# A 13-row V ring, U slots released by twos, three index buffers, and a landing wait ahead of each gather

### Which function is being tuned?

```python
def _peer(h, w_peer_q, peer_sub_keys, peer_u, peer_v):
    q = (h @ w_peer_q).reshape(B, S, PEER_HEADS, 2, PEER_HALF)
    s = jnp.einsum('bshcd,hcnd->bshcn', q, peer_sub_keys)
    top_s, top_i = lax.top_k(s, PEER_TOPK)
    cand = top_s[..., 0, :, None] + top_s[..., 1, None, :]      # 16 x 16 sums
    cand_idx = top_i[..., 0, :, None] * PEER_N_KEYS + top_i[..., 1, None, :]
    best_s, best_pos = lax.top_k(cand, PEER_TOPK)
    expert_idx = jnp.take_along_axis(cand_idx, best_pos, axis=-1)
    g = jax.nn.softmax(best_s, axis=-1)
    ...
    u = peer_u[ib]
    a = jax.nn.gelu(jnp.einsum('td,ted->te', hb, u))
    return jnp.einsum('te,ted->td', gb * a, peer_v[ib])

x = _layernorm(ALPHA * x + (1 + gt2) * p) * ln2_g + ln2_b
```

### What was edited?

V rows from the third group on go round through 13 slots (the 8 old ones and 5 rows of `ln1` and `cond`, behind a wait until these are out of use); U slots are taken again two by two as the dot products get done; `idx` has three parts; and before each gather GpSimd waits until the gather issued four earlier has landed (`row_landed`, `IN_FLIGHT = 4`). The order of the gathers is the same. The readers of the V rows (TensorE's products, shown, and VectorE's few rows at the end) index the new slots and semaphores.

```diff
@@ -64,6 +64,12 @@
 GT1, SH2, SC2, GT2 = range(4)
 LN_G, LN_B = 0, 1
 UROW, VROW, ROWS = 4, 12, 16
+IN_FLIGHT = 4
+VROWS_LATER = GROUP + 5
+V_ROWS = 2 * PAIRS * GROUP
+V_SLOT = [j % GROUP if j < 2 * GROUP else (j - GROUP) % VROWS_LATER for j in range(V_ROWS)]
+V_TURN = [V_SLOT[:j].count(V_SLOT[j]) for j in range(V_ROWS)]
+V_BEFORE = [max((i for i in range(j) if V_SLOT[i] == V_SLOT[j]), default=-1) for j in range(V_ROWS)]
@@ -154,7 +160,7 @@
         acol = small[:, 2822:2838].rearrange("p (a k) -> p a k", a=2)
         gcol = small[:, 2838:2854].rearrange("p (a k) -> p a k", a=2)
         wts = small[:, 2854:2870].rearrange("p (a k) -> p a k", a=2)
-        idx = small[:, 2870:2902].bitcast(U32)
+        idx = small[:, 2870:2918].bitcast(U32)
         def row(first, e):
             r = (first + e) % ROWS
@@ -162,6 +168,8 @@
         u_ring = [row(UROW, e) for e in range(GROUP)]
         v_ring = [row(VROW, e) for e in range(GROUP)]
+        v_ring += [ln1[:, 0, :], ln1[:, 1, :], cond[:, GT1, :], cond[:, SH2, :], cond[:, SC2, :]]
         def slot(b):
             return ring[:, SLOT[b] * KC * BLK:(SLOT[b] + 1) * KC * BLK]
@@ -194,7 +202,7 @@
         ln2_in = sem("ln2_in")
         wpq_in = [sem(f"wpq_in{i}") for i in range(2)]
         u_in = [sem(f"u_in{i}") for i in range(GROUP)]
-        v_in = [sem(f"v_in{i}") for i in range(GROUP)]
+        v_in = [sem(f"v_in{i}") for i in range(VROWS_LATER)]
         out_stored = sem("out_stored")
         consts = sem("consts")
@@ -343,31 +351,52 @@
             nc.gpsimd.affine_select(out=spat_nat, in_=spat_nat, compare_op=ALU.is_ge, fill=0.0, base=0,
                                     pattern=[[0, HEADS], [-1, P]], channel_multiplier=1).then_inc(spat_masked, 1)
-            def gather_pair(i, a):
-                p = 2 * i + a
-                def gather(table, dst, e, k, landed):
-                    nc.gpsimd.indirect_dma_start(
-                        out=dst[e], out_offset=None, in_=table[0],
-                        in_offset=bass.IndirectOffsetOnAxis(ap=idx[:, k:k + 1], axis=0)).then_inc(landed[e], 16)
-                pool.wait_ge(idx_ready, p + 1)
-                for g in range(2):
-                    n = 2 * p + g
-                    first = a * TOPK + g * GROUP
-                    pool.wait_ge(dots_done, GROUP * n + GROUP)
-                    for e in range(GROUP):
-                        gather(peer_u, u_ring, e, first + e, u_in)
-                    for e in range(GROUP):
-                        if e % 2 == 0:
-                            pool.wait_ge(v_used, GROUP * n + e + 2)
-                        gather(peer_v, v_ring, e, first + e, v_in)
-            for i in range(0, PAIRS // 2):
-                gather_pair(i, 0)
-                gather_pair(i, 1)
+            def gather(table, dst, n, e, landed):
+                p = n // 2
+                k = p % 3 * TOPK + n % 2 * GROUP + e
+                nc.gpsimd.indirect_dma_start(
+                    out=dst, out_offset=None, in_=table[0],
+                    in_offset=bass.IndirectOffsetOnAxis(ap=idx[:, k:k + 1], axis=0)).then_inc(landed, 16)
+            def u_row(n, e):
+                if e == 0 and n % 2 == 0:
+                    pool.wait_ge(idx_ready, n // 2 + 1)
+                if n == 0:
+                    if e == 0:
+                        pool.wait_ge(dots_done, GROUP)
+                elif e % 2 == 0:
+                    pool.wait_ge(dots_done, GROUP * n + e + 2)
+                gather(peer_u, u_ring[e], n, e, u_in[e])
+            def v_row(n, e):
+                j = GROUP * n + e
+                if e % 2 == 0:
+                    before = max(V_BEFORE[j], V_BEFORE[j + 1])
+                    pool.wait_ge(v_used, GROUP + max(before + 1, 0))
+                if j == 2 * GROUP:
+                    pool.wait_ge(h2_ready, 2 * TILES)
+                gather(peer_v, v_ring[V_SLOT[j]], n, e, v_in[V_SLOT[j]])
+            def row_landed(m):
+                n, kind, e = m // (2 * GROUP), m // GROUP % 2, m % GROUP
+                j = GROUP * n + e
+                if kind:
+                    pool.wait_ge(v_in[V_SLOT[j]], 16 * (V_TURN[j] + 1))
+                else:
+                    pool.wait_ge(u_in[e], 16 * (n + 1))
+            for n in range(2 * PAIRS):
+                for e in range(GROUP):
+                    if 2 * GROUP * n + e >= IN_FLIGHT:
+                        row_landed(2 * GROUP * n + e - IN_FLIGHT)
+                    u_row(n, e)
+                for e in range(GROUP):
+                    row_landed(2 * GROUP * n + GROUP + e - IN_FLIGHT)
+                    v_row(n, e)
         @block.scalar
@@ -807,10 +836,10 @@
                                      .broadcast_to([P, 2, TOPK, TOPK]), ALU.mult))
                 step(V.tensor_reduce(sel, oh, AX_X, ALU.add))
                 assert step.n == TOPK_STEPS, step.n
-                if not (isinstance(p, int) and p == 0):
-                    dve.wait_ge(v_used, p * TOPK - TOPK + GROUP)
-                V.scalar_tensor_tensor(out=idx[:, a * TOPK:(a + 1) * TOPK], in0=sel[:, 0:TOPK], scalar=float(NKEYS),
+                if p >= 3:
+                    dve.wait_ge(v_used, GROUP + (p - 2) * TOPK)
+                V.scalar_tensor_tensor(out=idx[:, p % 3 * TOPK:(p % 3 + 1) * TOPK], in0=sel[:, 0:TOPK], scalar=float(NKEYS),
                                        in1=sel[:, TOPK:2 * TOPK], op0=ALU.mult, op1=ALU.add).then_inc(idx_ready, 1)
             def weights(p, a, g):
@@ -1152,11 +1182,12 @@
                     n = 2 * p + g
                     rows = PE_ROWS if n == 2 * PAIRS - 1 else range(GROUP)
                     for i, e in enumerate(rows):
-                        pe.wait_ge(v_in[e], 16 * (n + 1))
+                        j = GROUP * n + e
+                        pe.wait_ge(v_in[V_SLOT[j]], 16 * (V_TURN[j] + 1))
                         pe.wait_ge(diag_ready, GROUP * n + i + 1)
                         end = p % HEADS == HEADS - 1 and (g, i) == (1, len(rows) - 1)
                         for m in range(2):
-                            last = T.matmul(bank[ACC_BANKS[t][m]][:], diag_of(p, g)[:, e, :], v_ring[e][:, m * BLK:(m + 1) * BLK],
+                            last = T.matmul(bank[ACC_BANKS[t][m]][:], diag_of(p, g)[:, e, :], v_ring[V_SLOT[j]][:, m * BLK:(m + 1) * BLK],
                                             start=False, stop=end, skip_group_check=True)
```

More of the change, by code:

```diff
@@ L861, in own_rows @@
                 for e in DVE_ROWS:
-                    dve.wait_ge(v_in[e], 16 * (n + 1))
+                    j = GROUP * n + e
+                    dve.wait_ge(v_in[V_SLOT[j]], 16 * (V_TURN[j] + 1))
                     if e == DVE_ROWS[0]:
-                        link(V.tensor_scalar(base, v_ring[e], wts[:, 1, e:e + 1], None, ALU.mult))
+                        link(V.tensor_scalar(base, v_ring[V_SLOT[j]], wts[:, 1, e:e + 1], None, ALU.mult))
                     else:
-                        link(V.scalar_tensor_tensor(out=base, in0=v_ring[e], scalar=wts[:, 1, e:e + 1], in1=base,
+                        link(V.scalar_tensor_tensor(out=base, in0=v_ring[V_SLOT[j]], scalar=wts[:, 1, e:e + 1], in1=base,
                                                     op0=ALU.mult, op1=ALU.add))
```

### What did one profiled run look like?

How to read it: one execution, slowest core, us unless ns; L and a number is a source line. 1 busy time by engine, 2 the same in 40 slices (tenths; PEclk the granted TensorE clock), 3 DMA queues, 4 the chain that set the end, 5 groups by cost and what they waited for, 6 DMA issues and landing times.

```text
span 929.9 us, 8411 instructions
## 1 busy us (share of the span) xinstructions
PE 780.9 (84%) x2726; PEld 454.4 (49%) x2726; DVE 606.9 (65%) x1359; ACT 192.4 (21%) x483; POOL 491.0 (53%) x529
## 2 busy tenths in 40 slices
PE   5999999999959598796979778796978879696974
PEld 5877588787625254353535334352534435352321
DVE  6426586316489957658585857748585865778556
ACT  1012122210232313122121213212121312213111
POOL 1000000000277777777777777777677777777671
PEclk8799999999979798998989898897989899897987
DMA  9999985484499999999999999999999999999994
GB/s 346 365 376 339 337 302 206 181 271 137 161 398 409 409 401 410 409 409 409 409 409 409 409 409 408 406 409 410 371 411 409 410 409 408 410 385 409 409 410 167
DMA packets 112282, 338.48 MB, mean 364 GB/s; under 512 B 9184, under 2 KB 20976, under 8 KB 112112
## 3 DMA queue, kind: packets, MB, share of 16 engines
q0 software_dynamic: 73728, 268.47, 72.8%
q1 hardware_dynamic: 35936, 67.11, 20.2%
q10 hardware_dynamic: 2576, 2.37, 0.8%
HBM read 336.87 MB, written 1.05 MB: 363 GB/s over the span
## 4 chain that ended last, share of the span: by engine, by line
PE 43%; POOL 21%; DMA 14%; DVE 12%; issue 9%; ACT 1%; SPq 0%; DVEq 0%; POOLq 0%; ACTq 0%
POOL ring L351 21%; PE bank L1159 21%; DMA ring<-in_peer_u_dram,small 12%; PE bank L987 11%; PE bank L1090 3%; PE bank L980 3%; DVE ring L832 3%; DMA ring<-in_w_cond_dram 2%; PE bank L1104 1%; DVE ln L609 1%; DVE small L777 1%; PE h_ps L953 1%; DVE small L780 1%; DVE small L778 1%; DVE small L779 1%
## 5 line engine op out<-in xcount | busy, mean ns | idle before, releaser
L832 DVE CUSTOM_DVE_ANT_0 ring<-ring,h_ps 128x1024 f32<-128x1024 f32 x256 | 312.0, 1221 | 180.2 <-DMA ring<-in_peer_u_dram,small 170.0
L351 POOL DMA_INDIRECT ring<-in_peer_u_dram,small x256 | 247.3, 966 | 280.2 <-DVE small L813 202.4
L1159 PE MATMUL bank<-ring,small 128*128 128x512 f32 x512 | 260.1, 673 | 119.6 <-ACT small L519 119.6
L351 POOL DMA_INDIRECT ring<-in_peer_v_dram,small x256 | 239.8, 937 | 96.4 <-issue 63.5
L1159 PEld LDWEIGHTS bank<-ring,small 128*128 128x128 f32 x512 | 110.3, 219 | 259.9 <-issue 259.9
L1159 PE MATMUL bank<-ring,h_sb 128*128 128x512 f32 x500 | 219.9, 598 | 5.8 <-ACT h_sb L519 5.8
L1159 PEld LDWEIGHTS bank<-ring,h_sb 128*128 128x128 f32 x500 | 94.9, 192 | 120.9 <-issue 120.9
L987 PE MATMUL bank<-hT,ring 128*128 128x256 f32 x448 | 101.2, 386 | 1.1 <-ACT hT L402 1.1
L987 PEld LDWEIGHTS bank<-hT,ring 128*128 128x128 f32 x448 | 85.7, 193 | 15.7 <-issue 4.4
L1123 PEld LDWEIGHTS bank<-hT,wpq 128*128 128x128 f32 x512 | 59.6, 192 | 7.6 <-issue 7.2
L1123 PE MATMUL bank<-hT,wpq 128*128 128x128 f32 x512 | 59.9, 275 | 0.3 <-ACT hT L418 0.3
(11 more groups left out here) (159 smaller groups left out, 510.4 us busy)
## 6 DMA issues: line engine op xcount, KB each, us to landing
ring<-in_w_cond_dram SPq DMA_DIRECT2D x10, 2048.0 KB, 13.9
ring<-in_w_in_dram SPq DMA_DIRECT2D x8, 2048.0 KB, 12.5
wpq<-in_w_peer_q_dram SPq DMA_DIRECT2D x8, 1024.0 KB, 12.0
ring<-in_w_cond_dram SPq DMA_DIRECT2D x4, 1024.0 KB, 14.5
ring<-in_w_out_dram SPq DMA_DIRECT2D x2, 2048.0 KB, 10.9
ring<-in_peer_u_dram,small POOLq DMA_INDIRECT x256, 8.4
ring<-in_peer_v_dram,small POOLq DMA_INDIRECT x256, 8.4
ring<-in_w_in_dram SPq DMA_DIRECT2D x2, 1024.0 KB, 15.6
```

The source lines that it names most:

```text
L351: nc.gpsimd.indirect_dma_start(out=dst[e], out_offset=None, in_=table[0], in_offset=bass.IndirectOffsetOnAxis(ap=idx[:, k:k + 1], axis=0)) ...
L832: V.tensor_tensor_reduce(u_ring[e], u_ring[e], h_ps[:], 1.0, 0.0, ALU.mult, ALU.add, acol[:, g, e:e + 1]).then_inc(dots_done, 1)
L1159: last = T.matmul(bank[ACC_BANKS[t][m]][:], diag_of(p, g)[:, e, :], v_ring[e][:, m * BLK:(m + 1) * BLK], start=False, stop=end, skip_group ...
```

### How fast was the old version?

| | |
|---|---|
| time, median of 3 runs | 932.34 us (932.32 to 932.57) |
| the profiled execution: its time, its span | 931.64 us, 929.9 us |
| busy: TensorE, VectorE, GpSimd, ScalarE | 84%, 65%, 53%, 21% of the span |
| queue of the gathers (software_dynamic) | 268.47 MB, 72.8% of 16 DMA engines' span |
| GpSimd, line 351, 256 U and 256 V gathers | 247.3 and 239.8 us busy, 966 and 937 ns each |
| GpSimd idle before line 351, for TensorE's line 1159 | 31.7 us, 47 times, longest 1.3 us |
| VectorE idle before line 832, for U rows to land | 170.0 us, 39 times |

### Faster or slower?

Change in run time: +13.8%.

| | before | after |
|---|---|---|
| time, median | 932.47 us (932.15 to 934.34, 8 runs) | 1062.01 us (1056.20 to 1065.14, 8 runs) |
| ratio | | 1.138, 95% interval 1.1356 to 1.1405: slower |
| profiled execution, time and span | 931.64, 929.9 us | 1062.56, 1060.8 us |
| first to last gather issued | 248.5 to 908.8 us | 250.0 to 1042.9 us |
| from the last issue to the end of the span | 21.1 us | 17.9 us |

The span grew by 131 us, and the growth lies between the first and the last gather: 660.3 us before, 792.9 us after. Per step of the stream (511 of them) that is 1.29 us and 1.55 us.

What follows compares the result with a forecast made beforehand. The transfer engines were taken to bound the gather stream; capped at four in flight, 508 gathers at 1.48 us take 749 us in place of 656, about 90 us more, less a few for the holes: 1020 us, range 925 to 1100.

Steps and rivals of the forecast that it cites:

- the transfer engines bound the stage: Gather stream from about 250 us on: 512 gathers at 409 GB/s, 1.28 us each, 656 us of 660.
- the holes of the stream: Slow stretches of the gather stream, chiefly 12 us at 348 GB/s: closing them gives some 2 us there, 5 us altogether.
- The forecast's step of 5.9 / 4 = 1.48 us: Gather stream with four in flight: a quarter of the landing time per gather, 749 us over 508 gathers in place of 656.
- the other side: Gather stream: unqueued landing plus gap, 4.7 us, is below four transfers, so four keep engines full; about 927 us; faster 0.27.
- A stretch of before with landings of 6.9 us at 348 GB/s: Around 656 to 664 us, about five in flight; landings staying near 6.9 us would give 1.75 us a gather, about 1150.

### Why was the prediction right, and where its sum was off?

The main cause of the measured 1062.0 us (932.5 before, ratio 1.138) is the new wait: it lets only four gathers be in flight, a landing with four in flight takes 5.9 us, and so the stream of 512 gathers runs at 338 GB/s in place of 409. With the wait taken out and all else of the change kept, the kernel took 932.7 us; with the wait alone put into the kernel before, 1080.1 us; with the wait put on the gather eight ahead in place of four, 934.1 us.

- That the transfer engines bound the stage, so that removing GpSimd's waits could win only the holes of the stream, was right. GpSimd's wait on TensorE fell from 31.7 to 15.5 us in the kernel without the new wait, and the time stayed (ratio 1.0003). The 5 us forecast for the holes, the short stretches below the full rate, did not come. The two largest did close (3.5 us). In the one execution that was profiled, 1.6 us of it went in a slower start, 0.5 us in a later first issue, and the rest in a longer run-out: the 16 shares of a gather had drifted 8.5 us apart by then, and the last 4 us of the stream ran at 25 GB/s, a sixteenth of the full rate.
- That the wait would turn the stream from one limited by transfer rate into one limited by landing time was right. In the chain of work that ended last, transfers have 68% of the span in place of 14%, and it runs, in the stretch looked at, by landings of 5.0 to 6.3 us with a gap of 0.26 us, each four gathers after the one before.
- The forecast's step of 5.9 / 4 = 1.48 us, from landings at the start of the stream with four to five in flight, had the landing right (5.9 us measured) and left out a term. The hit on 5.9 us owes something to luck: the gathers that it was read from were among the first of the stream, issued while two to five were in flight and landing after 5.3 to 6.5 us, not a stream that held four. The term left out is the gap: the next issue starts only 0.3 us after the landing. The forecast names it for GpSimd's issue and adds it in its count of the other side, but not in its own sum. With it the step is 6.2 / 4 = 1.55 us, as measured, and 511 steps take 792 us; the measured stretch is 792.9. The missing 0.075 us a step is 38 of the 42 us between the 1020 us forecast and the 1062 us measured; most of the rest is that the sum counted 508 steps where the stream has 511.
- A stretch of before with landings of 6.9 us at 348 GB/s was read as what some five in flight cost. With a steady five in flight the landings took 6.1 us and the rate was 399 GB/s. The count itself was near (5.5 in the mean from 660 to 672 us), but the cause was another: just before, GpSimd had waited for TensorE ahead of every second V gather, and from 650.5 to 660.8 us the gathers came 1.72 us apart. Nor was it the depth that made these landings long. Of the gathers issued from 656 to 664 us, the first of the 16 semaphore increments by which a landing is counted came after 3.7 to 4.3 us, much as for a gather alone (3.8 to 3.9 us), and the last after 6.9 to 7.8 us: some shares were behind already (of the gathers issued from 636 to 648 us the first and the last increment lay 4.7 us apart).
- The other side was that an unqueued landing of 4.4 us plus a gap of 0.3 us is less than four transfers (5.13 us), so that four just suffice. It failed at its first step: the landing does not stay at that of an unqueued gather until the engines are full. It was 4.9 us with two in flight and 5.9 us with four, when the engines moved 203 and 338 of 409 GB/s. From one to two the growth is all in late shares, from two to four a third of it is: of 1.0 us more, 0.7 had passed when the first of the 16 increments came.

The issues ahead of the slow stretch of before, in its timeline (start us, us, the wait that ended last):

```profile
652.73 0.94 POOL L351 DMA_INDIRECT ring<-in_peer_v_dram,small  x1 [1.26 <-PE bank L1159]
...
656.16 0.94 POOL L351 DMA_INDIRECT ring<-in_peer_v_dram,small  x1 [1.26 <-PE bank L1159]
...
659.60 0.94 POOL L351 DMA_INDIRECT ring<-in_peer_v_dram,small  x1 [1.25 <-PE bank L1159]
```

A landing counts 16 engines: the Trainium skill, "DMA: Bandwidth & Descriptors", section "Why a DMA increments its semaphore by 16 and not by 1", says that the engines of a transfer finish independently and that only the full count of 16 means that all has landed. The traces agree: the first and the last of the 16 increments of a gather lay 0.6 us apart for a gather alone, 1.6 us with four in flight, and 8.5 us at the end of the stream without the cap, where the last share came in alone at 25 GB/s. The Trainium skill, "DMA: Bandwidth & Descriptors", section "Latency and other measured facts", says that two of the 16 engines are usually slower than the rest on transfers issued by GpSimd, with a cause it calls a guess. No run here names the engine that was late.

The Trainium skill, "DMA: Bandwidth & Descriptors", section "Anatomy of one DMA", gives 2.0 us + bytes / 436e3 for one transfer. For 0.524 MB that is an estimate of 3.2 us, or of 4.1 us if the 0.94 us of issue come on top; the shortest landings here, 4.0 to 4.5 us, agree with the second. It is the time of a gather alone, and the runs with two and four in flight show that the depth needed cannot be counted from it.

### What carries over to other kernels?

A wait for the landing of the k-th transfer back turns a stream into one of (landing time + issue gap) / k a transfer. Before putting such a cap in, take the landing time from a stretch that steadily has that many in flight, add the gap, and compare with the transfer time at the full rate; the time of a transfer alone is too small a number. Use means and leave a margin: with five in flight the medians came to just the 1.28 us of the full rate, and the kernel still took 947.1 us. Here six in flight were needed, four cost 14%, and some twelve in place of seven won nothing, since a deeper queue only makes landings longer (15.9 us in place of 8.4). Where the transfer engines are full, freeing the issuing engine from waits buys holes at most, and these can be spent again when the stream runs dry.

### What did the runs show of the hardware?

- The landing of a gather of 128 rows of 4 KB grew with the depth well before the engines were full: 4.9 us at two, 5.9 at four, 6.1 at five, 7.4 at six, 9.8 at eight.
- The DMA share does not show it: at four in flight the mean share read 0.94 while the rate was 338 of 409 GB/s, and at five 1.01 with 399. The rate has to be read beside it.
- The 16 shares of one gather do not finish together: from the first to the last of its semaphore increments it is 0.6 us for a gather alone, 1.35 us with two in flight, 1.6 with four, 4.05 with eight. Without a cap it grew along the stream, from 1.2 us to 8.5 us in 650 us; at four in flight it stayed where it was.
- A deep queue runs out slowly: with landings of 15.9 us the end of the stream took 8.5 us from full rate to none, with landings of 8.4 us only 2.6 us.
